# Expert blocks: the down product in three fp32r passes, its weights in two transfers behind the first and second weight unit

**Profiler page.** One profiled execution on the slowest core, in us unless ns is written; L12 is line 12 of the kernel. 1 busy time (PEld: TensorE's weight loads), 2 busy tenths in 40 slices (PEclk: granted clock), 3 DMA queues, 4 the chain that ended last, 5 costly groups with the idle time before them and its releaser, 6 DMA issues. The chain is left out here.

```text
span 3132.8 us, 35850 instructions
## 1 busy us (share of the span) xinstructions
PE 2995.8 (96%) x13604; PEld 2278.2 (73%) x13604; DVE 1664.4 (53%) x2818; ACT 1266.9 (40%) x1920; POOL 1091.5 (35%) x538
## 2 busy tenths in 40 slices
PE   6899999999989999999999999999999998999998
PEld 4676677888866667788887677878777886666664
DVE  5577673222246758432213663656777146666664
ACT  4365434223245553422324454323444234554443
POOL 1242344444423324344342654444444431000001
PEclk9999999999999999999998999999999999999999
DMA  6122563433421137474332333733432325899995
GB/s 231 54 61 75 181 199 111 148 127 101 118 81 55 61 101 242 127 305 149 95 115 77 132 122 115 225 90 113 120 112 68 94 101 229 329 381 382 381 381 208
DMA packets 188504, 501.22 MB, mean 160 GB/s; under 512 B 20080, under 2 KB 98032, under 8 KB 172224
## 3 DMA queue, kind: packets, MB, share of 16 engines
q1 hardware_dynamic: 165808, 417.24, 39.4%
q0 software_dynamic: 13200, 49.32, 4.0%
q10 hardware_dynamic: 9344, 32.61, 3.0%
HBM read 463.83 MB, written 35.29 MB: 159 GB/s over the span
## 5 line engine op out<-in xcount | busy, mean ns | idle before, releaser
L3089 POOL TENSOR_TENSOR w_lo<-ring,w_hi 128x1024 fp32r<-128x1024 f32 (+1 forms) x375 | 900.2, 2403 | 1370.3 <-ACT w_hi L1574 1370.1
L745 PE MATMUL banks<-h_lo,w_hi 128*128 128x512 f32 x2104 | 824.8, 392 | 0.0
L1574 ACT ACTIVATE w_hi<-ring 128x1024 fp32r<-128x1024 f32 (+1 forms) x375 | 388.7, 1038 | 545.9 <-DMA ring<-in_w_all 471.0
L744 PE MATMUL banks<-hx_hi,w_hi 128*128 128x512 f32 (+2 forms) x1400 | 588.4, 420 | 12.6 <-DVE tmp L2532 6.9
L746 PE MATMUL banks<-hx_hi,w_lo 128*128 128x512 f32 (+2 forms) x1400 | 551.2, 394 | 0.0
L745 PEld LDWEIGHTS banks<-h_lo,w_hi 128*128 128x128 f32 x2104 | 397.2, 189 | 86.7 <-issue 10.2
L744 PEld LDWEIGHTS banks<-hx_hi,w_hi 128*128 128x128 f32 (+2 forms) x1400 | 264.7, 189 | 126.9 <-issue 56.5
L746 PEld LDWEIGHTS banks<-hx_hi,w_lo 128*128 128x128 f32 (+2 forms) x1400 | 264.3, 189 | 60.4 <-issue 0.2
L744 PE MATMUL banks<-hf_hi,w_hi 128*128 128x512 f32 x704 | 274.7, 390 | 0.7 <-DVE h_lo L2255 0.7
L746 PE MATMUL banks<-hf_hi,w_lo 128*128 128x512 f32 x704 | 274.0, 389 | 0.0
L2574 DVE TENSOR_TENSOR arena<-sgs,banks 128x512 f32<-128x512 f32 x44 | 30.3, 689 | 314.5 <-PE banks L746 314.5
(11 more groups left out here) (462 smaller groups left out, 5163.1 us busy)
## 6 DMA issues: line engine op xcount, KB each, us to landing
ring<-in_w_all SPq DMA_DIRECT2D x352, 512.0 KB, 3.9
arena<-in_w_all SPq DMA_DIRECT2D x26, 2048.0 KB, 14.0
arena<-in_w_all SPq DMA_DIRECT2D x100, 512.0 KB, 4.9
ring<-in_w_all SPq DMA_DIRECT2D x46, 1024.0 KB, 7.4
arena<-in_w_all SPq DMA_DIRECT2D x25, 1024.0 KB, 9.3
x<-in_w_all SPq DMA_DIRECT2D x23, 1024.0 KB, 9.5
abuf<-in_w_all SPq DMA_DIRECT2D x32, 512.0 KB, 5.0
routed<-abuf POOLq DMA_DIRECT2D x1, 12288.0 KB, 52.2
```

The lines of the kernel that those rows point to most:

```text
L744: pe.matmul(bank[0:m, :], upper, hi, start=first, stop=False)
L745: pe.matmul(bank[0:m, :], upper, lo, start=False, stop=False)
L1574: act.activation(hi_at(u)[:, 0:n], raw_at(u)[:, 0:n], ACT.Copy).then_inc(w_upper, 1)
L3089: pool.tensor_tensor(lo_at(u)[:, 0:n], raw_at(u)[:, 0:n], hi_at(u)[:, 0:n], ALU.subtract)\
```

**Timings so far.**

| | us |
|---|---|
| median of 3 runs | 3133.07 (3132.41 to 3136.28) |
| the profiled execution, its own time | 3134.4 |
| its span, first to last instruction | 3132.8 |
| of it the expert blocks, first gate matmul of block 3 to that of block 22 | 2701.18 to 3065.29 |

**Reference program.**

```python
def expert_block(args):
    xb, e = args
    return (jax.nn.silu(xb @ w1[e]) * (xb @ w3[e])) @ w2[e]      # 1024 -> 512, 512 -> 1024
ys = lax.map(expert_block, (xs, blk_expert)).reshape(P, D) * slot_w[:, None]
out = jax.ops.segment_sum(ys, slot_tok, num_segments=N + 1)[:N]
```

**Patch.** Blocks 1 to 21 run down in three fp32r passes like gate and up: 24 matmuls in place of 8 plain ones. For that ACT writes down_hi (four instructions of 128x1024) and hidb_hi (one of 128x512, which takes the hidden values from PSUM), and DVE writes down_lo (four subtractions of 128x1024) and hidb_lo (one of 128x512, in the place of the copy). Blocks 0 and 22 keep the plain product. There is one down_hi, and there are two down_lo, which lie over the raw weights. The 2 MB of down weights are issued as two transfers of 1 MB, the first behind u0 and the second behind u1 of the next block. Before, they were one transfer behind u3.

```diff
             for b in range(3, N_BLK):
                 if b == E_N:
                     router_told(sp, "experts_known")
-                gate_and_up(b)
-                down_in(b - 1, (b - 1) % 2, b - 1)
+                e = expert(b)
+                unit_in(e, b, 0)
+                sp.wait_ge(sem("d_done"), b - 1)
+                down_part(last, (b - 1) % 2, 0)
+                unit_in(e, b, 1)
+                down_part(last, (b - 1) % 2, 1)
+                unit_in(e, b, 2)
+                unit_in(e, b, 3)
+                last = e
...
+            def split_down_block(b, par):
+                pe.wait_ge(sem("hidden_in"), b + 1)
+                pe.wait_ge(sem("yd2_done"), b + 1)
+                for k in range(4):
+                    pe.wait_ge(sem("hid_split"), 4 * b + (LAYERS * FF_T + k - 3))
+                    rows_hi, rows_lo = hidb_hi[:, k * P:(k + 1) * P], hidb_lo[:, k * P:(k + 1) * P]
+                    for half in range(2):
+                        cols = slice(half * SEQ, (half + 1) * SEQ)
+                        pe.matmul(sc_b[half], rows_hi, down_hi[:, k, cols], start=(k == 0), stop=False)
+                        pe.matmul(sc_b[half], rows_lo, down_hi[:, k, cols], start=False, stop=False)
+                    for half in range(2):
+                        cols = slice(half * SEQ, (half + 1) * SEQ)
+                        mm = pe.matmul(sc_b[half], rows_hi, down_lo[par][:, k, cols], start=False, stop=(k == 3))
+                mm.then_inc(sem("d_done"), 1)
...
-            def step(b):
+            def step(b, par=None):
                 act.wait_ge(sem("hidden"), b)
+                if par is not None:
+                    upper_down(b - 1, par)
                 gate_half(b)
                 upper_weights(b + 1, (0, 1))
                 upper_rows(b + 1)
                 upper_weights(b + 1, (2, 3))
+                upper_hidden(b)
...
+            def lower_hidden(b):
+                dve.wait_ge(sem("hid_upper"), 5 * b + (LAYERS * FF_T - 4))
+                TT(hidb_lo, aux, hidb_hi, SUB).then_inc(sem("hidden_in"), 1)
+
+            def lower_down(b, par):
+                for k in range(4):
+                    dve.wait_ge(sem("hid_upper"), 5 * b + (LAYERS * FF_T + k - 3))
+                    TT(down_lo[par][:, k, :], down[par][:, k * D:(k + 1) * D], down_hi[:, k, :], SUB).then_inc(sem("hid_split"), 1)
...
-            def block_step(b, par, first=False):
+            def block_step(b, par, first=False, split=True):
+                if split:
+                    lower_down(b - 1, 1 - par)
                 lower_weights(b + 1, (0,))
                 gated_block(b)
                 lower_weights(b + 1, (1,))
                 lower_rows(b + 1)
                 lower_weights(b + 1, (2, 3))
                 made_half(b - 1, 1 - par, first)
-                hidden_turned(b)
+                lower_hidden(b)
```

More of the change, by code:

```diff
@@ L467, in two_blocks @@
         moe = part(KC, SEQ)
+        htok_at = cursor[0]
         htok = part(QT, D)
+        wdown_at = cursor[0]
         wdown = part(4 * D)
@@ L480, in two_blocks @@
         down = [wdown, flat(merged2)]
+        down_lo = [halves("down_lo%d" % n, "arena", at, 4, D) for n, at in enumerate((wdown_at, 0))]
+        down_hi = halves("down_hi", "arena", htok_at, 4, D)
+        split_at = -(-cursor[0] // 64) * 64
+        hidb_hi, hidb_lo = (halves("hidb_%s" % n, "arena", split_at + at, SEQ) for n, at in (("hi", 0), ("lo", SEQ)))
+        assert split_at + 2 * SEQ <= ARENA - QT * 32, split_at
         SLOT = 4 * UNIT
@@ L691, in down_in, with down_part, unit_in @@
                     sp.wait_ge(sem("d_done"), freed)
-                sp.dma_start(down[par], part_of(e, 2)).then_inc(sem("wd_in%d" % par), 16)
+                for half in range(2):
+                    down_part(e, par, half)
+            def down_part(e, par, half):
+                cols = slice(half * 2 * D, (half + 1) * 2 * D)
+                sp.dma_start(down[par][:, cols], part_of(e, 2)[:, cols]).then_inc(sem("wd_in%d" % par), 16)
+            def unit_in(e, b, u):
+                sp.wait_ge(sem("unit_used"), 4 * b + (u - 3))
+                cols = slice(u % 2 * (SLOT // 2), (u % 2 + 1) * (SLOT // 2))
+                sp.dma_start(slot_raw[u], part_of(e, u // 2)[:, cols]).then_inc(w_in[u], 16)
             for p in range(2):
@@ L702, in _ @@
             gate_and_up(2)
+            last = expert(2)
             for b in range(3, N_BLK):
@@ L1483, in down_block @@
             def down_block(b, par):
-                pe.wait_ge(sem("wd_in%d" % par), 8 * (b - par) + 16)
+                pe.wait_ge(sem("wd_in%d" % par), 16 * (b - par) + 32)
                 pe.wait_ge(sem("hidden_in"), b + 1)
@@ L1506, in _ @@
                 if b == 2:
-                    down_block(1, 1)
+                    split_down_block(1, 1)
                 turn_hidden(b)
@@ L1514, in _ @@
                     rows_in(b + 1, n)
-                    down_block(b - 1, n)
+                    split_down_block(b - 1, n)
                     turn_hidden(b)
@@ L2172, in _, with upper_hidden, upper_down @@
             upper_weights(1, (2, 3))
-            def step(b):
+            def upper_hidden(b):
+                act.wait_ge(sem("hidden_turned"), b + 1)
+                act.activation(hidb_hi, aux, ACT.Copy).then_inc(sem("hid_upper"), 1)
+            def upper_down(b, par):
+                act.wait_ge(sem("wd_in%d" % par), 16 * (b - par) + 32)
+                for k in range(4):
+                    act.activation(down_hi[:, k, :], down[par][:, k * D:(k + 1) * D], ACT.Copy).then_inc(sem("hid_upper"), 1)
+            def step(b, par=None):
                 act.wait_ge(sem("hidden"), b)
+                if par is not None:
+                    upper_down(b - 1, par)
                 gate_half(b)
@@ L2179, in step @@
                 upper_weights(b + 1, (2, 3))
-            for b in (1, 2):
-                step(b)
+                upper_hidden(b)
+            step(1)
+            step(2, 1)
             with act.Fori(1, (N_BLK - 1) // 2 - 1) as i:
                 for n in range(2):
-                    step(2 * i + (n + 1))
-            step(N_BLK - 2)
+                    step(2 * i + (n + 1), n)
+            step(N_BLK - 2, 0)
             act.wait_ge(sem("hidden"), N_BLK - 1)
+            upper_down(N_BLK - 2, 1)
             gate_half(N_BLK - 1)
@@ L3048, in block_step @@
                 made_half(b - 1, 1 - par, first)
-                hidden_turned(b)
+                lower_hidden(b)
             for b in (1, 2):
-                block_step(b, b % 2, True)
+                block_step(b, b % 2, True, b == 2)
             with dve.Fori(1, (N_BLK - 1) // 2 - 1) as i:
@@ L3056, in _ @@
             block_step(N_BLK - 2, 1)
+            lower_down(N_BLK - 2, 1)
             gated_block(N_BLK - 1)
```

**Forecast.** PE was taken to bound the kernel before, at 19.16 us per block. 19 periods at 20.6 add 27.4, block 2 to 3 adds 2.4, the last down saves 1.4: +28.4 on 3134.4, less 1.3, gives 3161 us, range 3138 to 3178.

**After the run.** The edit cost 0.74% of the run time.

The changed kernel took 3156.07 us (median of four runs, 3151.79 to 3165.82), the kernel before 3134.68 (four runs in turn with it, 3132.41 to 3139.28): ratio 1.0074, interval 1.0060 to 1.0088. Slower by 21 us, where the forecast was 3161 and slower.

The account below looks back on a forecast made before the run.

Parts of the forecast that it names:

- The chain over DVE: From u3's landing through DVE's ordered work to the start two blocks on: 16.4 us, so two periods take L + 16.4.
- One of the prediction's own signs of being wrong: In the new profile, DVE still idle ahead of u0 or u1 for ACT would show the forecast wrong.
- L: Phase in a block at which u3 lands: forecast 24.8 us, low end 22.6, against 20.8 before and break-even at 21.9.
- PE's saving: Down product on PE: 24 matmuls in 5.50 us in place of 6.87, saving 1.37 us per block.
- block 2's 21.73 us: Time for seven MB from u0's issue to the last landing in the old trace's block 2, used to forecast u3's landing.
- The clock: Rival: PE's waits ahead of gate make its clock fall, up to +15 us, 3177 us; chance of full price 0.12.
- The likeliest case: The DVE chain with late u3, without a lasting fall of the clock: 20.6 us per period, chance 0.70.
- The second path: From u1's landing, no earlier than phase 12.9, to the rows' end, 4.65 us: alone it allows a 17.7 us period.
- The small terms: Outside the 19 periods: +2.4 us from block 2 to 3, and -1.4 us for the last split down.
- throughput wins: Rival: DMA keeps u3's landing below phase 21.9, DVE's 17.9 us per block bounds, some 3108 us; chance 0.08.
- the change evens out: Rival: u3 lands at phase 21.9 to 22.6, period 19.2 to 19.5, within 6 us of before; chance 0.10.

Follow-up runs that it names:

- Runs 4 and 10: First: the changed kernel plus two filler matmuls after each block's hidden values, 3146.62 us. Second: the changed kernel with transfers ordered u0, u1, half down, u2, u3, half down, 3140.74 us.
- runs 5 and 9: First: changed kernel with two of four down parts behind the next block's rows, 3145.62 us. Second: changed kernel with DVE's down subtractions cut to 64 columns, 3141.28 us.
- the second profile: The changed kernel run once more, unchanged, also called its second run: 3158.87 us, ratio 1.0072 to the kernel before.
- Run 6: The changed kernel with transfers ordered u0, u1, down's first half, u2, second half, u3: 3163.70 us, ratio 1.0087 to the kernel before.
- Run 7: The changed kernel, two down parts behind the next rows, transfers u0, u1, half down, u2, u3, half down, a semaphore per half: 3121.84 us.

**Why the prediction came out as it did.**

**The chain over DVE.** Right, in place and size. Forecast: 16.4 from u3's landing to the start two blocks on. Measured: 16.3 as the least and as the median of the 18 blocks, in both profiles of the change; in the rest of the blocks it is 17 to 21, and there u1 sets the start. Its single sizes held too: four down parts 4.54 from start to start (2881.62 to 2886.16) against 4.72, with ACT ahead of DVE in them. One of the prediction's own signs of being wrong did show, DVE idle ahead of u1 for ACT (0.70 at 2868.40), in the blocks that u1 sets. DVE is busy for 17.3 per period (318.50 of 380 us), against 17.9. Runs 4 and 10 move L and runs 5 and 9 the way behind it, and the sum follows, in 5 and 9 only as far as u1 allows.

**PE's saving.** Right: 5.57 against 5.50. It is wholly swallowed by the wait, 1.8 us a block in the mean (34.7 over 19). The forecast of 2 to 3 us in each block holds for every second one.

**L.** The number 24.8 was met in blocks with a fallen clock (phase 24.8 above) and was 1.5 too high for the rest (23.3, and 23.3 in run 4). The step that was off was to take block 2's 21.73 us for ordinary blocks: there it is 20.2. So the forecast of a period at full clock was 20.6, and run 4 shows 19.8.

**The clock.** This is the step that failed. The likeliest case left it at 1.00 and gave its lasting fall a small chance, although the row on block 2 showed the mechanism and its 1.6 us. It fell in 9 and 8 of 18 blocks. It does limit itself, as the rival said: in one block the wait is 2.1 to 2.9 us and the clock falls, in the next the slow matmuls have used up most of the wait, 1.0 to 1.4 is left as a rule and the clock stays. But that hardly lowers the price. The chain runs through the blocks with a fallen clock, so a late u3 in every second block lengthens each pair of periods by the 1.5 us from 23.3 to 24.8. That is 0.75 per period, or 14 us over 19 periods. Run 4 measured 0.6 to 0.8 per period, and 9.5 to 12.3 us by the medians, against the rival's +15. This error (0.6 to 0.8 per period too little) and that in L (0.75 per period too much) cancel, which is why 20.6 met 20.63 (20.43 in the second profile). The number was right by two errors of opposite sign, which is luck.

The page of the Trainium skill that the prediction named, TensorE: Matmul & The Clock Gate, "HAM oscillation", has each round start slow. Here the measurement differs: only about every second one does (9 and 8 of 18).

**The second path.** "It comes second" held in every second block alone. u1 was put at phase 12.9 (7.1 + 2877.87 gives 12.9 in a full-clock block), but 15.8 in a block with a fallen clock. Run 6 shows that this cost nothing on top, since u3 fixes the sum of two periods; runs 5 and 9 show that u1 takes over as soon as the chain of u3 is shortened.

**The small terms.** From block 2 to block 3 the change took 22.84 (2704.59 less 2681.75) against 21.29 before, +1.5, and in its second run 21.51, +0.2; forecast was +2.4. The saving of 1.4 in the last split down was eaten by block 22's gate and up, which took 12.6 us at a fallen clock; from S(22) to the end of the span are 67.5 us in both kernels. In the second run the clock did not fall there (gate and up 11.0), and the stretch took 66.2, which is the saving forecast.

**The rivals.** That throughput wins failed where it was said to decide, on u3's landing: 23.3 at full clock, and never below 23.0 in the 18 blocks of either profile. Run 7 shows a higher rate, 398 GB/s, but in another order. That the change evens out failed for the same reason. (The chances of the two slower cases, 0.70 and 0.12, give 0.82 and not the 0.81 stated.)

**Left open.** Why u3 lands 20.2 us after u0's issue, where the same bytes at run 7's rate would need 18.4. It does so both in a block whose u0 went out 1.3 us ahead of the last u3's landing (2875.15 and 2876.45) and in one that found DMA idle (nothing moved from 2895.4 to 2897.2). Why single landings scatter by 2 to 3 us. And what decides whether a wait near two us lets the clock fall: waits of 1.84 (run 10) and 2.09 were followed by a fall, two of 2.35 and 2.38 were not.

**What to carry to other kernels.**

When work is added to an engine that runs its list in order, look for the transfer behind whose use it is queued, and follow the list until it meets itself: here it took two blocks, so that each us of later landing and each us of added work cost half a us per block. Neither half of such a change need cost anything alone, so they must be tested apart and together. Order the transfers by when their first reader comes, give parts their own signal, and keep the last-landing one off the list that leads to the next start; and where a wait of some two us appears in every round on PE, price the clock as well: here it cost most of its full price though it fell only in about every second round.

**What was not expected of the hardware.**

- In the two profiles of the change, from block 3 on, waits of 2.1 to 2.9 us ahead of gate and up were followed by a granted clock of 0.66 to 0.69 over the next five us, a mean of the levels 1.2 and 2.4 GHz, and in one block by 0.50, the lower level. Waits up to 1.9 us were followed by 1.00, and so were two of 2.35 and 2.38. So the clock alternated from block to block as a rule, at 0.96 in the mean, and gate and up took 12.5 to 12.6 in a block with a fallen clock (13.6 in the one at 0.50) in place of 11.0.
- Matmuls of 1.9 us on constants in the wait kept the clock at 1.00 and gave back 9.5 to 12.3 us by the medians, although they are work for nothing.
- One core moved 398 GB/s over 350 us, all engines at work beside it, where before 379 looked full at a DMA share of 0.98.
